# A hybrid decoder block on eight cores: order of the loads in the key and value beats, place of the inversions, and query loads by head

**Profiler page.** The page is one execution under the profiler, slowest core; times in us unless marked ns, Lnnn a source line. Parts: engine busy times, 40 slices in busy tenths (PEclk is TensorE's granted clock), DMA queues, the critical chain, the costliest instruction groups (busy, mean ns, idle before and its releaser), DMA issues.

```text
span 856.1 us, 13462 instructions; the slowest of 8 cores (843.9 to 856.1 us)
## 1 busy us (share of the span) xinstructions
PE 806.2 (94%) x5077; PEld 703.9 (82%) x5077; DVE 469.0 (55%) x910; ACT 345.1 (40%) x671; POOL 367.1 (43%) x221
## 2 busy tenths in 40 slices
PE   4999999999998896999989999999999699999997
PEld 3677888888886785888889999999989588989885
DVE  4883948655421226919573235455534545564994
ACT  5771212111463653410223342542234536556662
POOL 2772101111342444212347656666755646545520
PEclk9999999999999898999999999999999889999999
DMA  7521222123787988471596669965889747835881
GB/s 193 179 99 50 111 87 74 73 74 100 139 236 173 240 244 213 134 197 50 153 243 194 189 182 231 258 189 162 233 174 267 187 151 213 201 108 179 276 276 50
DMA packets 114192, 145.17 MB, mean 170 GB/s; under 512 B 32272, under 2 KB 80592, under 8 KB 110800
## 3 DMA queue, kind: packets, MB, share of 16 engines
q1 hardware_dynamic: 105984, 123.31, 52.8%
q10 hardware_dynamic: 8144, 21.01, 7.9%
HBM read 107.55 MB, written 36.73 MB: 169 GB/s over the span
## 4 chain that ended last, share of the span: by engine, by line
PE 76%; DMA 13%; DVE 4%; ACT 3%; issue 2%; SPq 1%; POOL 1%; DVEq 0%; ACTq 0%
PE bank L1038 18%; PE bank L1039 18%; PE bank L1040 18%; PE bank L1044 9%; DMA low_all<-dec 6%; PE bank L1290 2%; DMA k_in<-k_parts 2%; PE bank L1328 2%; PE bank L1078 2%; DVE s_buf L1842 1%; DMA w_slot<-w_own 1%; DMA ktok_all<-ktok_a 1%; PE bank L1265 1%; PE bank L1241 1%; PE bank L1313 1%
## 5 line engine op out<-in xcount | busy, mean ns | idle before, releaser
L918 POOL TENSOR_TENSOR w_r<-w_slot,w_r 128x1024 fp32r<-128x1024 f32 x68 | 172.0, 2530 | 219.6 <-ACT w_r L1431 217.1
L1038 PE MATMUL bank<-xT_hi,w_r 128*128 128x512 f32 x512 | 205.7, 402 | 11.1 <-DVE xT_lo L1842 9.0
L1040 PE MATMUL bank<-xT_hi,w_r 128*128 128x512 f32 x512 | 201.1, 393 | 0.0
L1039 PE MATMUL bank<-xT_lo,w_r 128*128 128x512 f32 x512 | 201.1, 393 | 0.0
L1431 ACT ACTIVATE w_r<-w_slot 128x1024 fp32r<-128x1024 f32 (+1 forms) x74 | 74.7, 1029 | 156.4 <-DMA w_slot<-w_full 76.2
L1038 PE MATMUL bank<-xo_hi,w_r 128*128 128x256 f32 (+1 forms) x448 | 131.9, 294 | 1.2 <-POOL w_r L918 0.8
L1039 PE MATMUL bank<-xo_lo,w_r 128*128 128x256 f32 (+1 forms) x448 | 127.1, 284 | 0.0
L1040 PE MATMUL bank<-xo_hi,w_r 128*128 128x256 f32 (+1 forms) x448 | 126.8, 283 | 0.0
L1038 PEld LDWEIGHTS bank<-xT_hi,w_r 128*128 128x128 f32 x512 | 97.5, 190 | 34.1 <-DVE xT_lo L1842 10.7
L1039 PEld LDWEIGHTS bank<-xT_lo,w_r 128*128 128x128 f32 x512 | 97.5, 190 | 20.5 <-issue 1.0
L1040 PEld LDWEIGHTS bank<-xT_hi,w_r 128*128 128x128 f32 x512 | 97.1, 190 | 20.7
(11 more groups left out here) (229 smaller groups left out, 1443.3 us busy)
## 6 DMA issues: line engine op xcount, KB each, us to landing
w_slot<-w_own SPq DMA_DIRECT2D x56, 512.0 KB, 5.6
kv_saved<-stage ACTq DMA_DIRECT2D x8, 1024.0 KB, 4.1
k_in<-k_parts SPq DMA_DIRECT2D x8, 1024.0 KB, 11.2
w_slot<-w_full SPq DMA_DIRECT2D x14, 512.0 KB, 4.5
stage<-x_pieces SPq DMA_DIRECT2D x6, 1024.0 KB, 5.8
wb_raw<-w_branch SPq DMA_DIRECT2D x24, 256.0 KB, 4.8
kT<-kv_saved SPq DMA_DIRECT2D x16, 256.0 KB, 6.8
dec<-cum_rows SPq DMA_DIRECT2D x16, 256.0 KB, 5.6
```

Of the source, the lines that this page charges most:

```text
L918: return pool.tensor_tensor(out_, a, b, op)
L1038: pe.matmul(dst, lhs[0], rhs[0], start=first, stop=False)
L1039: pe.matmul(dst, lhs[0], rhs[1], start=False, stop=False)
L1040: return pe.matmul(dst, lhs[1], rhs[0], start=False, stop=last)
```

**Old kernel.**

| what | value |
| --- | --- |
| median of 3 runs | 862.15 us (860.24 to 862.23) |
| the profiled execution | 857.95 us |
| its span on the slowest core (core 3) | 856.1 us |
| spans of the eight cores | 843.9 to 856.1 us |
| TensorE busy | 806.2 us (94%) |
| VectorE, ScalarE, GpSimd busy | 469.0, 345.1, 367.1 us |
| SyncE's DMA queue, share of 16 engines | 52.8% |
| TensorE busy from 257 to 300 us, from 300 to 343 us | 37.38 and 34.70 of 43.00 us |
| TensorE busy from 425 to 455 us | 27.14 of 30.00 us |
| TensorE busy from 660 to 692 us | 24.10 of 32.00 us |

**Computes.**

```python
# x: (1, 2048, 1024) float32, 4 heads of 128 in A and in B, chunks of 64 in A
h = rms_norm(x, norm_pre)
proj = h @ w_in                     # q, k, v, z, b, a of A; q, k, v, z of B; b, c, x, z of C; gates
# A: per chunk and head
lower = strict(k_beta @ k.T * decay)
sol = triangular_solve(eye + lower, [v_beta, k_beta * exp(g)])
for each chunk:                     # a scan
    v_new = u - w @ state
    o = q_dec @ state + qk @ v_new
    state = state * g_last + k_dec.T @ v_new
# B: per head, two maps
s = q @ k.T - slope * dist          # causal
p = softmax(s[0]) - lam * softmax(s[1])
o = p @ v
...
out = merged @ w_out
x = x + rms_norm(out, norm_post)
```

**Patch.** In a beat that begins a unit, the next chunk's keys and decays are asked for before the next wide weight and no longer after it. The two batches of inverses start behind beats 15 and 23 instead of 14 and 21. Behind the beats, chunk 0's loads are asked for before own weight 4. The queries of heads 1 to 3 were one pair of loads; now head 1's come alone, and those of heads 2 and 3 come just before their keys. The first part of head 1's keys is asked for behind the fourth own of the scan's last round, the second behind the first own of the attention stage, where both came behind the second own. The values of heads 1 to 3 are asked for one item later, behind that item's first own.

```diff
--- before.py
+++ after.py
@@ -99,7 +99,7 @@
 DECS = 4
 BATCH = 8
 GRAM_FROM = 2
-INV_FROM, INV_BEATS = (14, 21), (6, 7)
+INV_FROM, INV_BEATS = (15, 23), (6, 7)
 BLOCK_CHUNKS = (BATCH + 2, BATCH + 3, BATCH + 3, BATCH + 4)
 
 FIRST_OWNS = 5
@@ -741,11 +741,11 @@
             sp.wait_ge(cum_stored, 16)
             load_gram(0)
             for n, (u, rb) in enumerate(BEATS):
-                if rb == 0 and u + 1 < len(FULL):
-                    load_wide(WIDE.index(u + 1))
                 c = n - GRAM_FROM
                 if 0 < c + 1 < TILES:
                     load_gram(c + 1)
+                if rb == 0 and u + 1 < len(FULL):
+                    load_wide(WIDE.index(u + 1))
                 if c in BLOCK_CHUNKS:
                     load_blocks(0, [s for s in range(SUBS) if BLOCK_CHUNKS[s] == c])
                 if 0 <= c - 1 < TILES:
@@ -793,8 +793,8 @@
                     sp.dma_start(Ts[p][at, :, at], diag[b, s, c % BATCH].rearrange("t h i j -> i (t h) j")
                                  ).then_inc(diag_ld[p], 16)
 
+            load_chunk(0)
             load_own(4)
-            load_chunk(0)
             for o in range(1, 4):
                 load_own(o + 4)
             load_chunk(1)
@@ -808,6 +808,8 @@
                     if c == TILES and o == CHUNK_OWNS[c][1]:
                         early_over(sp)
                         load_values(0)
+                    if c == TILES and o == CHUNK_OWNS[c][3]:
+                        load_keys(1, [0])
                 if c + 2 < TILES:
                     load_chunk(c + 2)
                 if 2 <= c < 2 + OWN_TILES:
@@ -833,7 +835,7 @@
                     load_keys(0, [1])
                 if c == TILES - 1:
                     sp.wait_ge(own_evac, OWNS.index(("sb", H - 1, COL_SC + (H - 1) * P)) + 1)
-                    load_queries(1, H, A["q_rest_ld"])
+                    load_queries(1, 2, A["q_rest_ld"])
 
 
             def load_wb(n):
@@ -873,18 +875,19 @@
                     sp.wait_ge(A["score"], scores_before(ITEMS))
                     for d in range(2):
                         load_gates(d)
-                for o in att_owns(j):
+                h, t = j // OWN_TILES, j % OWN_TILES
+                for n, o in enumerate(att_owns(j)):
                     store_own(o - 1)
                     load_own(o + 4)
-                if j == -1:
-                    load_keys(1)
-                h, t = j // OWN_TILES, j % OWN_TILES
-                if t == 0 and 0 <= h < H - 1:
-
-                    sp.wait_ge(A["turned"], turns_to_values(h))
-                    load_values(h + 1)
+                    if n == 0 and j == -1:
+                        load_keys(1, [1])
+                    if n == 0 and t == 1 and 0 <= h < H - 1:
+
+                        sp.wait_ge(A["turned"], turns_to_values(h))
+                        load_values(h + 1)
                 if t == 1 and 0 <= h < H - 2:
                     sp.wait_ge(A["score"], scores_before(j + 1))
+                    load_queries(h + 2, h + 3, A["q_rest_ld"])
                     load_keys(h + 2)
             store_own(N_OWN - 1)
 
@@ -1278,8 +1281,8 @@
                 h, t = j // OWN_TILES, j % OWN_TILES
                 if t == 0 and m == 0 and groups[0] == 0:
                     pe.wait_ge(k_ld[h % 2], 32 * (h // 2 + 1))
-                    if h == 1:
-                        pe.wait_ge(A["q_rest_ld"], 32)
+                    if h:
+                        pe.wait_ge(A["q_rest_ld"], 32 * h)
                 for g in groups:
                     if g >= item_groups(j):
                         continue
```

**Effect.** The edit cost 1.0% of the run time.

The changed kernel is slower: against before its time is 1.0104, with a 95% interval of 1.0065 to 1.0142, which on 861.19 us is 9 us more. The two undisturbed executions took 869.81 and 871.57 us; the median of all four, 889.92 us, also holds two (908.28 and 932.72 us) in which a die ran at a lower clock, and is not used.

The account below looks back on a forecast made before the run. It took TensorE to be the bound nearly everywhere, so only its waits could pay. 7.5 us from attention plus 2 from the beats minus 0.5 for own weight 4 made 9 us less, 862.15 to 853 us, range 844 to 861.

Parts of the forecast that it names:

- earlier keys remove perhaps half of the 5.5 us: In the beats: asking for a chunk's keys earlier removes about half of TensorE's 5.5 us wait for them.
- The inverses are a chain of their own on VectorE, with two round trips to HBM, and it hardly starts sooner: Behind the beats: the chain's end releases the copy at 422.50 us, so TensorE, about 10 us sooner, waits for it.
- I keep 2 us of the 10: At the end of the beats: of about 10 us TensorE gains there, 2 us remain after waiting for the copy.
- the slack of 1 us: Before the own blocks: copy at 422.50 us, 2.7 us long, against TensorE's last block read at 425.03; just over 1 us.
- One beat later the input is there almost in time, so most of the 8.5 us wait goes: In the beats: with inverses one beat later, most of TensorE's 8.5 us wait for VectorE's product of the decays goes.
- The 7.2 us wait should go. Of the 9 us I count 7.5: In attention: earlier loads end TensorE's wait for head 1's keys; with the slow clock 9 us, 7.5 counted.
- the slow clock behind it: In attention: matmuls after the wait for head 1's keys run slower, put at 2 us in all, an estimate.
- Own weight 4, now behind chunk 0's loads, costs about 0.5 us net: Behind the beats: loading own weight 4 after chunk 0's loads costs about 0.5 us net.
- strongest way to the slower side: Later second batch puts the copy 6 us after TensorE's present time, own weight 4 costs 5 us more; 865.5 us.

**Why the prediction was wrong.**

It forecast 853 us, 9 us less; measured are 9 us more, outside its range. The main cause of the measured slowdown is the new order in the beats, the next chunk's keys and decays asked for ahead of the next wide weight. Alone it made the kernel 5.8 us slower (ratio 1.0068), with it undone the change costs 3.2 us instead of 9, and with the weight asked for behind the stores instead of between the decays and the stores it costs nothing that the measurement shows (1.0017, 0.9992 to 1.0042).

The step that failed: "earlier keys remove perhaps half of the 5.5 us", the term that valued the new order of the loads as a gain of 2 to 3 us. It priced the order by the one load that comes sooner and not by what the weight is now ahead of. Before SyncE asks for a chunk's decays it waits for the landing of the lower matrix stored in the beat before, and the 512 KB of the weight moved from behind that store to in front of it: the interval from one decays' load to the next grew around a weight from 7.4 to 11.6 us in the mean. On the slowest core TensorE's wait for a chunk's keys rose from 5.5 to 9.7 us. On that core the weight asked for at 312.30 us landed at 319.15, and the lower matrix stored behind it at 313.85 landed at 323.97. The Trainium skill, "DMA: Bandwidth & Descriptors", section "Queues, rings and completion order", states that on each DMA engine the descriptors of one queue are consumed in ring order, though a later one may finish its write before an earlier one. These landings came in the order of issue, so the trace agrees.

"The inverses are a chain of their own on VectorE, with two round trips to HBM, and it hardly starts sooner": TensorE was to wait for the copy xo_lo, which waits for the stored inverses. That was right where only the inversion beats move: the first inverse row came at 323.5 us instead of 323.0, and TensorE waited for the copy on all eight cores. "I keep 2 us of the 10" still failed: nothing was kept (1.0012). The forecast had read the limit from the slowest core; on six of the eight the copy did not wait for the stored inverses before. It also gave the copy 2.7 us, where its two parts took 1.33 us together on that core; the slack of 1 us fits the 1.33. With the order changed alone the copy waited for the stores on no core, and the delay ran through TensorE's own beats, which took 199.3 us instead of 194.0 from the first transpose of keys to the first own block. With everything changed both paths are late. The beats lag by the same loop, and with the inverses one and two beats later the copy now ends last on every core. The first row came 9.8 us later in the mean and 16.2 us on the slowest core, the first own block 8.7 and 14.2 us. From the first row to the end of the copy it is 96.2 us before and 96.8 after in the mean, but that is not one fixed length: single cores took 95.4 to 98.0 us before and 94.2 to 101.4 after.

"One beat later the input is there almost in time, so most of the 8.5 us wait goes" was right, and worth nothing: with the inversion beats moved alone that wait fell to 1.1 us on the slowest core, the Gram products ended 5 us sooner in the mean, and the kernel took 1.0012 of before (0.9978 to 1.0047), since TensorE then waited for the copy. With everything changed but those beats the kernel took 1.0194. That this is more than the 1.0104 with them isn't explained: the first own block comes at the same time in both (429.2 and 429.6 us), and the way from there to the scan and attention are 1.8 and 1.6 us longer without them. Why was not tested.

"The 7.2 us wait should go. Of the 9 us I count 7.5" failed as a sum. The wait for head 1's keys went on all eight cores, and attention took 127.8 us instead of 127.4; with its loads changed alone 128.7. While TensorE waited for head 1's keys, from 678.5 to 685.7 us on the slowest core, the softmax of the item before went on (GpSimd scaled its part from 682.3 to 684.3 us). Without the wait TensorE comes to that result sooner than it is ready: it stands 6.6 us for VectorE's part instead of 0.9. And the earlier work puts VectorE's combination beside GpSimd's subtractions, where it takes 4.44 us instead of 2.34. The Trainium skill, "SBUF — State Buffer", section "Who interferes with whom", states that a VectorE instruction with two SBUF inputs contends with a GpSimd instruction that reads SBUF. VectorE's combination reads both maps from SBUF and GpSimd's subtractions read there too, and both are longer in this trace, so it agrees. For the queries that now stand ahead of head 2's keys the forecast took off 1.5 us; TensorE waits 1.5 us for these keys on the slowest core, and with attention's loads changed alone 2.2 us in the mean for those of heads 2 and 3 together, so that term was of the right size. The one that failed is the wait itself, 7.2 us and the slow clock behind it counted as won.

"Own weight 4, now behind chunk 0's loads, costs about 0.5 us net" came out about right in kind: in the three kernels that have it the way from the first own block to the scan is 2.0 to 3.8 us longer than before and the scan 2.1 to 3.2 us shorter. It was read from those traces, and not run alone. The weight itself landed 11.5 to 12.6 us after the first own block in these three, 8.5 to 9.0 us in the five others (means); that it alone makes the way longer is an inference. On core 1 ScalarE waits 7.21 us for an own weight in that place, kernel after:

```profile
439.86 1.06 ACT L1434 ACTIVATE w_r<-w_slot 128x1024 fp32r<-128x1024 f32 x1 [7.21 <-DMA w_slot<-w_own]
```

The forecast's strongest way to the slower side (865.5 us; its terms add up to 865.65) had the later second batch as its cause, with the copy 6 us behind TensorE. The copy does end last with the later batches, but TensorE waits only 2.1 us for it in the changed kernel and 2.5 us with that move alone (means), and that move alone cost nothing that the measurement shows.

**What to carry to other kernels.**

In a queue with waits in program order, look for the loop: which landing does the issuing engine itself wait for next, and what will now be queued ahead of that transfer. A bulk load belongs behind the stores whose landing paces the loop, and putting it later in the program can still put it earlier for the one transfer that counts. When a wait on the bounding engine goes, first list what ran under it; the time is only won if that other work is done in time as well. And where two paths end almost together, look on every core which one the next stage waits for: the slowest core showed a limit here that six of the others did not have.

**What the runs showed of the hardware.**

A 256 KB store of a lower matrix took 6.1 us from issue to landing in the median of core 3, kernel before. With a 512 KB load, a 128 KB load and a 256 KB store ahead of it, issued within 1.6 us before it, it took 10.1 us, and the decays that wait for this landing were asked for 10.2 us after the store (313.85 to 324.04 us on core 3, kernel after). VectorE's combination of 128x2048 elements took 2.34 us beside an idle GpSimd and 4.44 us beside two subtractions, whose own time rose from 4.73 to 6.77 us for the pair: each engine lost about 2 us, and the three together took about as long as one after another (7.07 us).
